# Attention groups: where own blocks, the halo and the gating stand among the score buffers

## What was changed

Score buffers now hold groups and halo steps only, in strict turn. Within each slot the own and the adjacent block are moved to the first two places of one group, chosen by a rule. The halo step stands at place 20 of each head instead of last. Gate scores, mask transposes and modulation rows use an output bank that no slot uses at the time, in parts: at fixed places of the head, with waits of the next user of that bank. The quarter of an own block in which every key is later than every query is left out of scores, bias, values and, where it stands first, of the exponential; the bias table shrinks from 640 to 388 columns. The 13 VectorE steps of gating become 16 and are spread over other places. The halo's eight bias additions become one.

```diff
+        GOPS = 16
+        HALO_AT = 20
+        place = lambda gi: gi if gi < HALO_AT else gi + 1
+
+        first_unit = [sum(4 * s + 4 for s in range(n)) for n in range(9)]
+        fin_at = {1} | {place((first_unit[s + 1] - 1) // 3) + 2 for s in range(7)}
+        near_group = []
+        for s in range(8):
+            ok = [g for g in range((first_unit[s] + 2) // 3, 48) if 3 * g + 1 < first_unit[s + 1] - 1]
+            near_group.append(0 if s == 0 else next(g for g in ok if place(g) - 1 not in fin_at | {HALO_AT}))
+        slot_id = lambda h, s: 9 * h + (s if s < 5 else s + 1)
...
+                far = [n for n in range(4 * s + 2)]
+                own_b, at = 4 * s + 3, 3 * near_group[s] - first_unit[s]
+                seq = [(n, "far") for n in far[:at]] + [(own_b, "own"), (own_b - 1, "adj")] + [(n, "far") for n in far[at:]]
+                units += [(s, n, kind, slot_id(h, s), i == 0, i == len(seq) - 1) for i, (n, kind) in enumerate(seq)]
             groups = [units[i:i + 3] for i in range(0, len(units), 3)]
-            for gi, us in enumerate(groups + [None]):
-                it = dict(kind="grp" if us else "halo", h=h, gi=gi, units=us, e=n_exp, unit0=n_unit, bias0=n_bias, gate=None, ada=None)
-                n_exp += 1
+            groups.insert(HALO_AT, None)
...
+                it["lo"] = 128 if us and us[0][2] == "own" else 0
...
+        GATE_PE = {17: "a", 19: "b", 42: "Ta", 44: "Tb", 46: "Tc"}
+        GATE_DVE = {18: (0,), 19: (1,), 24: (2,), 25: (3,), 26: (4,), 27: (5,), 32: (6,), 33: (7,), 34: (8, 9), 35: (10,), 36: (11, 12), 43: (13,), 45: (14,), 46: (15,)}
+        ROW_HEADS = (2, 3, 4, 5)
+        ADA_PE = {33: 0, 35: 1}
+        ADA_DVE = {33: 0, 37: 1}
...
+                    if kind == "own":
+                        o, q0, nq = (256, 0, 256) if ktl == 0 else (128, 128, 128)
+                    else:
+                        o, q0, nq = ktl * 256, 0, 256
+                    mm = e.matmul(bank(3 * sp + i, nq, off=o), lhsT=Kaug[hb_][0:96, kt * 128:(kt + 1) * 128],
+                                  rhs=Qaug[hb_][0:96, s * 256 + q0:s * 256 + q0 + nq], start=True, stop=True)
...
+        def tensor_slot_free(e, h, slot):
+            if slot >= 2:
+                e.wait_ge(fin_s, slot - 1)
+            if slot % 9 == 5 and h < 7:
+                e.wait_ge(gv_s, GOPS * (h + 1) + 2)
+            if slot % 9 == 8 and h in ROW_HEADS:
+                e.wait_ge(arow_s, 2 * h - 2)
...
+                    mm = e.matmul(bank(out_bank(slot), nq, off=q0), lhsT=Vaug[hb_][:, 2 * n + ktl, :], rhs=pf[:, 512 * i + o:512 * i + o + nq],
...
+        def tensor_ada(e, h, c):
+            i = h - 2
+            zb = out_bank(9 * h + 6)
+            if c == 0:
+                e.wait_ge(fin_s, 9 * h + 7)
+                e.wait_ge(ada_s, 8 * i + 8)
+            else:
+                e.wait_ge(arow_s, 2 * i + 1)
+            e.matmul(bank(zb, parts=1), lhsT=onesm[:, 0:1], rhs=aacc[:, c * 512:(c + 1) * 512], start=True, stop=True).then_inc(adamm_s, 1)
...
+        def tensor_between(e, h, p):
+            if h < 7 and p in GATE_PE:
+                part = GATE_PE[p]
+                if part == "a":
+                    e.wait_ge(fin_s, 9 * h + 4)
+                elif part == "Ta":
+                    e.wait_ge(fin_s, 9 * h + 8)
+                if part in ("a", "b"):
+                    tensor_gate1(e, h + 1, part, out_bank(9 * h + 5))
+                else:
+                    tensor_gateT(e, h + 1, part[1], out_bank(9 * h + 7))
+            if h in ROW_HEADS and p in ADA_PE:
+                tensor_ada(e, h, ADA_PE[p])
 
         def tensor_attention(e):
             e.wait_ge(km1_s, 1)
-            tensor_gate1(e, 0, psum[:, 6 * 512:6 * 512 + 544], None)
+            tensor_gate1(e, 0, "a", 6)
+            tensor_gate1(e, 0, "b", 7)
             tensor_gate_tail(e)
+            e.wait_ge(sg_s, n_sg)
+            e.wait_ge(ct_s, n_ct)
+            e.wait_ge(hT_s, NPOS)
+            e.wait_ge(p_s, len(p_no))
+            for i in range(3):
+                tensor_gateT(e, 0, "abc"[i], i)
             behind = []
...
+            for it in items:
+                tensor_scores(e, it)
+                behind.append(it)
+                if len(behind) > 2:
+                    tensor_pv(e, behind.pop(0))
+                tensor_between(e, it["h"], it["p"])
...
-                e.activation(out=pf[:, 0:n], in_=psum[:, it["sp"] * 1536:it["sp"] * 1536 + n], func=AF.Exp).then_inc(ex_s, 1)
+                e.activation(out=pf[:, lo:n], in_=psum[:, sp * 1536 + lo:sp * 1536 + n], func=AF.Exp).then_inc(ex_s, 1)
...
-                sf = psum[:, sp * 1536: sp * 1536 + 992].rearrange("p (k q) -> p k q", q=16)
-                tn = Tnear[:, h, 0:512].rearrange("p (k q) -> p k q", q=256)[:, :, 254:256]
-                for sl in range(8):
-                    v = sf[:, 8 * sl + 4:8 * sl + 6, 2 * sl:2 * sl + 2]
-                    tt = e.tensor_tensor(out=v, in0=v, in1=tn, op=ALU.add)
-                tt.then_inc(bias_s, 1)
+                sf = psum[:, sp * 1536 + 64:sp * 1536 + 64 + 1040].rearrange("p (s r) -> p s r", r=130)[:, :, 0:32].rearrange("p s (k q) -> p s k q", q=16)[:, :, :, 0:2]
+                tn = Tnear[:, h, 384:388].rearrange("p (k q) -> p k q", q=2).unsqueeze(1).to_broadcast([128, 8, 2, 2])
+                e.tensor_tensor(out=sf, in0=sf, in1=tn, op=ALU.add).then_inc(bias_s, 1)
...
-                    e.tensor_tensor(out=bank(bk), in0=bank(bk), in1=Tnear[:, h, 0:512], op=ALU.add).then_inc(bias_s, 1)
+                    e.tensor_tensor(out=bank(bk, 384, off=128), in0=bank(bk, 384, off=128), in1=Tnear[:, h, 0:384], op=ALU.add).then_inc(bias_s, 1)
...
+                h, p = it["h"], it["p"]
+                vector_bias(e, it)
+                behind.append(it)
+                if len(behind) > 2:
+                    n_pvslot = vector_fins(e, behind.pop(0), n_pvslot)
+                if h < 7:
+                    for op in GATE_DVE.get(p, ()):
+                        vector_gate(e, h + 1, op, out_bank(9 * h + (5 if op < 2 else 7)))
+                if h in ROW_HEADS and p in ADA_DVE:
+                    vector_mod_row(e, h, ADA_DVE[p])
```

More of the change, by code:

```diff
@@ L170, in build_nc @@
         Vaug0 = T2([64, 128], BF16)
-        Tnear = T2([8, 640], F32)
+        T2([2016], F32)
+        Tnear = T2([8, 388], F32)
         Vld = T2([64 * 64], BF16)
-        cmask = T2([640], F32)
+        T2([252], F32)
+        cmask = T2([388], F32)
         rb31 = T2([8], F32)
@@ L742, in build_nc @@
             for s in range(8):
-                own_b = 4 * s + 3
-                seq = [(0, "far"), (own_b, "own"), (own_b - 1, "adj")] + [(n, "far") for n in range(1, own_b - 1)]
-                units += [(s, n, kind, 8 * h + s + h, i == 0, i == len(seq) - 1) for i, (n, kind) in enumerate(seq)]
+                far = [n for n in range(4 * s + 2)]
+                own_b, at = 4 * s + 3, 3 * near_group[s] - first_unit[s]
+                seq = [(n, "far") for n in far[:at]] + [(own_b, "own"), (own_b - 1, "adj")] + [(n, "far") for n in far[at:]]
+                units += [(s, n, kind, slot_id(h, s), i == 0, i == len(seq) - 1) for i, (n, kind) in enumerate(seq)]
             groups = [units[i:i + 3] for i in range(0, len(units), 3)]
-            for gi, us in enumerate(groups + [None]):
-                it = dict(kind="grp" if us else "halo", h=h, gi=gi, units=us, e=n_exp, unit0=n_unit, bias0=n_bias, gate=None, ada=None)
-                n_exp += 1
+            groups.insert(HALO_AT, None)
+            for p, us in enumerate(groups):
+                it = dict(kind="grp" if us else "halo", h=h, p=p, units=us, e=len(items), unit0=n_unit, bias0=n_bias)
+                it["sp"] = it["e"] % 2
                 n_unit += len(us) if us else 1
@@ L752, in build_nc @@
                 it.update(unit1=n_unit, bias1=n_bias)
+                it["lo"] = 128 if us and us[0][2] == "own" else 0
                 items.append(it)
[L754 to L766, removed]
+        n_exp = len(items)
+        head_end = {h: 49 * h + 49 for h in range(8)}
+        GATE_PE = {17: "a", 19: "b", 42: "Ta", 44: "Tb", 46: "Tc"}
[3 more added lines that the diff above has]
+        ADA_DVE = {33: 0, 37: 1}
         qk_s, bias_s, ex_s, pv_s, pvslot_s, rden_s, fin_s = (
@@ L778, in build_nc @@
         mods_out, mod2_in, ada2c_in, g2c_in = (sem(n) for n in ("mods_out", "mod2_in", "ada2c_in", "g2c_in"))
[L780 to L789, removed]
         out_bank = lambda slot: 6 + slot % 2
@@ L840, in sync_attention @@
             for it in items:
[L841 to L849, removed]
+                h, p = it["h"], it["p"]
+                if p == 3 and h < 7:
+                    sync_head(e, h + 1)
+                if h in ADA and p % 4 == 1 and 5 <= p <= 33:
+                    sync_ada(e, h, (p - 5) // 4)
+                if p == 2 and 3 <= h <= 6:
+                    sync_mod_row(e, h - 3)
+                if p == 5 and h == 6:
                     sync_mod_cols(e)
```

(123 more changed lines are left out.)

89 lines of the change are left out of this document (20 added, 69 removed).

## The computation

```
gate  = q . mean(k of block n)             # blocks before the query's own
sel   = top 3 blocks of gate
logit = q.k/8 + bias[bucket(qpos - kpos)]  # own block (causal) and selected blocks
out   = softmax(logit) @ v
```

## Where the time went without the edit

| | before |
|---|---|
| time, median of 3 runs | 1964.59 us (lowest 1953.41) |
| the profiled execution's own time | 1963.58 us |
| its span on the slowest core | 1962.0 us |
| TensorE matmul busy | 1696.3 us (86%) |
| ScalarE busy | 1030.2 us (53%) |
| VectorE busy | 986.2 us (50%) |
| first and last exponential of attention start at | 625.6 and 1260.9 us |

### Profiler output for the unedited kernel

How to read it: one execution, slowest core, us unless ns; L and a number is a source line. 1 busy time by engine, 2 the same in 40 slices (tenths; PEclk the granted TensorE clock), 3 DMA queues, 4 the chain that set the end, 5 groups by cost and what they waited for, 6 DMA issues and landing times.

```text
span 1962.0 us, 38043 instructions; the slowest of 8 cores (1929.6 to 1962.0 us)
## 1 busy us (share of the span) xinstructions
PE 1696.3 (86%) x13982; PEld 1195.1 (61%) x13982; DVE 986.2 (50%) x1798; ACT 1030.2 (53%) x1157; POOL 607.6 (31%) x545
## 2 busy tenths in 40 slices
PE   0788988988886989899898999878677999999999
PEld 0445655555554777677777777634335888887444
DVE  3555654655444444635455343234445888887111
ACT  1344544544442888879788898712234555554000
POOL 0443433433333035728450000022221454534000
PEclk9999999999997999999999999979888999999999
DMA  9974344353427031422312107213443545452543
GB/s 251 187 169 121 106 111 123 99 141 107 124 68 201 2 97 40 135 71 65 103 34 50 50 2 156 63 49 93 135 110 73 63 54 60 54 61 33 134 108 97
DMA packets 163373, 186.37 MB, mean 95 GB/s; under 512 B 63796, under 2 KB 125620, under 8 KB 160440
## 3 DMA queue, kind: packets, MB, share of 16 engines
q1 hardware_dynamic: 103704, 153.91, 27.9%
q0 software_dynamic: 59488, 30.02, 12.3%
HBM read 169.75 MB, written 44.14 MB: 109 GB/s over the span
## 4 chain that ended last, share of the span: by engine, by line
PE 57%; DVE 14%; DMA 7%; issue 7%; ACT 7%; POOL 6%; SPq 1%; DVEq 0%; ACTq 0%; POOLq 0%
PE psum L1593 15%; PE psum L939 12%; PE psum L963 10%; PE psum L1628 8%; DVE arena L644 5%; POOL arena L723 5%; ACT arena L1028 5%; PE psum L1335 3%; DMA SGS<-arena 3%; PE psum L438 2%; DVE arena L652 2%; DMA arena<-ada_w 2%; DVE arena L630 2%; PE psum L1374 1%; PE psum L1376 1%
## 5 line engine op out<-in xcount | busy, mean ns | idle before, releaser
L1028 ACT ACTIVATE arena<-psum 128x1536 bf16<-128x1536 f32 x392 | 534.6, 1458 | 101.7 <-PE psum L939 71.7
L939 PE MATMUL psum<-arena 96*128 96x256 bf16 x2304 | 321.7, 276 | 62.5 <-ACT arena L1028 54.2
L1593 PE MATMUL psum<-arena 128*128 128x258 bf16 x2816 | 316.9, 276 | 8.4 <-ACT arena L1395 5.2
L963 PE MATMUL psum<-arena 128*128 128x256 bf16 x2304 | 322.0, 276 | 0.0
L438 PE MATMUL psum<-arena 128*128 128x512 bf16 x1312 | 300.8, 382 | 17.1 <-DVE arena L644 10.1
L1593 PEld LDWEIGHTS psum<-arena 128*128 128x128 bf16 x2816 | 277.4, 99 | 47.0 <-issue 8.7
L939 PEld LDWEIGHTS psum<-arena 96*128 96x128 bf16 x2304 | 206.2, 98 | 135.7 <-issue 85.6
L963 PEld LDWEIGHTS psum<-arena 128*128 128x128 bf16 x2304 | 227.2, 99 | 31.3
L438 PEld LDWEIGHTS psum<-arena 128*128 128x128 bf16 x1312 | 124.9, 98 | 165.3 <-issue 33.6
L1639 ACT ACTIVATE arena<-psum,arena 128x512 f32<-128x512 f32 x176 | 136.2, 776 | 147.9 <-PE psum L1593 138.2
L1628 PE MATMUL psum<-arena 128*128 128x512 bf16 x704 | 152.1, 379 | 1.7 <-DVE arena L1664 1.7
(11 more groups left out here) (141 smaller groups left out, 1798.0 us busy)
## 6 DMA issues: line engine op xcount, KB each, us to landing
arena<-xw SPq DMA_DIRECT2D x64, 512.0 KB, 4.1
arena<-ada_w SPq DMA_DIRECT2D x32, 512.0 KB, 3.9
arena<-wup POOLq DMA_DIRECT2D x44, 256.0 KB, 5.2
arena<-ada_w SPq DMA_DIRECT2D x8, 1024.0 KB, 24.4
arena<-w_in POOLq DMA_DIRECT2D x8, 1024.0 KB, 38.5
VS<-arena SPq DMA_DIRECT2D x16, 512.0 KB, 5.3
KS<-arena SPq DMA_DIRECT2D x16, 512.0 KB, 5.1
SGS<-arena SPq DMA_DIRECT2D x8, 1024.0 KB, 9.0
```

What stands on the lines that cost most here:

```text
L939: mm = e.matmul(bank(3 * sp + i, 256, off=ktl * 256), lhsT=Kaug[hb_][0:96, kt * 128:(kt + 1) * 128], rhs=Qaug[hb_][0:96, s * 256:(s + 1) * ...
L963: mm = e.matmul(bank(out_bank(slot), 256), lhsT=Vaug[hb_][:, 2 * n + ktl, :], rhs=PT[n_e % 3][:, 2 * i + ktl, :], start=first and ktl == 0 ...
L1028: e.activation(out=pf[:, 0:n], in_=psum[:, it["sp"] * 1536:it["sp"] * 1536 + n], func=AF.Exp).then_inc(ex_s, 1)
L1593: mm = e.matmul(bank(step_pair[j] * 2 + i, 258), lhsT=W[:, k, which * 128:(which + 1) * 128], rhs=h2T[:, k, 2 * st_ + i, :], start=k == 0, ...
```

## Measured

Change in run time: -2.9%.

The kernel after takes 1902.9 us (median of four runs, 1894.77 to 1906.24), 0.971 of the time before, 95% interval 0.9635 to 0.978. Two of the four runs of the kernel before (2086.28 and 2122.28 us) were disturbed by a lower granted clock on some cores and are left out of the ratio; in the experiments, stage times of the two kernels marked * are those of the four cores of the undisturbed die. Against the two other runs before, 1953.41 and 1964.59 us (mean 1959.0), the gain is 56 us, by the interval 43 to 72.

The account below looks back on a forecast made before the run. The attention stage, about 635 us, was taken as the bound, with stalls beyond a balanced TensorE and ScalarE. Savings of 42 us idle, 7 quarter and 6 clock made 55 us, giving 1908 us, range 1880 to 1940.

Parts of the forecast that it names:

- The time: Whole kernel: 1908 us, range 1880 to 1940; faster by over 2% given 0.76.
- The rest is stalls: Attention stage: about 70 us per head needed with halo steps, 79 taken; the remainder is ScalarE and TensorE idling.
- the stalls as a matter of biases behind reciprocals: Attention stage: own and adjacent blocks go first in one group, away from groups in which a reciprocal falls.
- The prediction's one example: Attention stage: a 1.76 us reciprocal holds VectorE when a bias is due; exponential 1.84 us late, next scores wait 1.81.
- Some 20 us of idle time ahead of the scores will stay: TensorE before scores: of 62.5 us idle, some 20 stay (64 biased groups, 0.3 us each), so 42 go.
- The quarter saves two half-width matmuls of 0.05 us per block, some 7 us: TensorE, own blocks: leaving out the quarter saves two half-width matmuls of about 0.05 us each, some 7 us in all.
- The clock: TensorE matmuls after idle time: the granted clock no longer falls, saving about 6 us.
- The sum: Attention stage: 42 us of idle time, 7 from the quarter and about 6 from the clock make 55 us.
- New waits in TensorE's stream could eat the gain: Waits on gating and output banks cost 1-2 us each; gain shrinks to 5 us or turns, about 1970; slower over 2%: 0.04.

Follow-up runs that it names:

- the two kernels marked: Order alone changed in the kernel before: stage 603.3 us; and the changed kernel with no avoidance of reciprocals: stage 587.1 us.

## Looking back

### Why the prediction was right in the sum, and wrong in its terms

The main cause of the outcome is shown: the attention stage got shorter by 52 us (629.8 to 577.5 us from the first to the last exponential) because TensorE hardly waits any more for exponentials that come late: ahead of the score matmuls it idled 9.7 us for ScalarE where it was 54.2, 44.5 of the 58 us between the two slowest cores. Another 15 us are TensorE's own busy time in the stage (578.6 and 563.7 us); by the medians of eight cores the two are 43 and 11. Three moves did it. Starting from the kernel before, the new order of the blocks alone took the stage to 603.3 us; gating, modulation rows and halo moved alone took it to 604.2; both together to 592.5; and the quarter left out on top, to 577.5.

Two steps of the prediction failed. It put the stalls down to biases that wait for reciprocals, and gave the moving of gating, rows and halo no price: alone it was worth 26 us, as much as the order (27). And it sized the left-out quarter at 7 us of TensorE's matmuls: it was worth 15.0, of which the matmuls made 2.5. That the sum came out all the same is luck, as the terms below show.

- **The time.** 1908 us and a gain of 56 were forecast; 1902.9 us was measured, 56 less than the 1959.0 us that the runs of 1953.41 and 1964.59 us before make on average. The forecast's base of 1964.59 us was one of these two, and sound.
- **The rest is stalls.** Right. The prediction read a bound of about 70 us a head beside the 79 taken, and the heads now take 71.1 us from halo to halo where no modulation row falls, and 73.1 where one does. The steady state was read rightly too: twelve matmuls every 1.32 to 1.35 us, and in the kernel before nine exponentials in 12.20 us, one every 1.34. The Trainium skill, ScalarE: Activation LUTs, section "What ACT_TABLE_LOAD costs", gives 186 ns plus 0.833 ns a column for an instruction with immediate scale and bias, and an overlap of about 93 ns between neighbours: 1466 ns for 1536 columns, and 1372 from one to the next. The trace agrees on the length, with means of 1462 to 1467 ns, and not on the pace: the nine start 1341 ns apart, an overlap of some 125. For 1408 columns the page gives 1359 where the trace has 1344.
- **The step that left one cause out of the reckoning: the stalls as a matter of biases behind reciprocals.** The prediction's one example was such a stall, and it took gating and rows as things that "no longer take a score buffer" in half a sentence, with no price. Alone, these and the halo are worth as much as the order, 26 us against 27. What they cost showed in the trace before: heads from halo to halo took 75.9 us with neither gating nor rows, 76.8 to 78.6 with gating, and 79.4 to 82.6 with both. With the order alone changed the same heads take 71.1, 73.6 and about 76 to 84: the order gives some 5 us in each of the first two kinds of head, and the 2.5 us and more that gating and rows cost stay. Keeping off reciprocals is only a part of what the order gives: in the changed kernel, with the own blocks put first but not kept away from reciprocals, the stage took 587.1 us, 10 more.
- **Some 20 us of idle time ahead of the scores will stay.** 12.0 stayed, 9.7 of them for ScalarE. Of the 62.5, 5.9 were a single wait ahead of the first scores, not a stall in the stage, which the prediction did not take apart. Most of the 64 biased groups now pass without the 0.3 us that was allowed for: the scores wait for ScalarE 24 times, at most 1.8 us. But the order and the moves alone did not bring it there: with the quarter computed, 26.7 us stayed.
- **The quarter saves two half-width matmuls of 0.05 us per block, some 7 us.** This term was mis-sized, and on the wrong engine. The quarter was worth 15 us, its matmuls 2.5 alone, its exponential 5.3, its bias 7.5. With two score buffers a biased group is a chain in series (scores, bias, exponential, then the scores that reuse the buffer), and each step that got shorter counts: 0.13 us of bias and 0.12 of exponential in each of 64 groups.
- **The clock.** 6 us were put down to matmuls that no longer run slow after a gap. The granted clock of the stage, in stretches of 10 us, lacks 10.3 us of full clock before and 3.8 after by the medians of the cores (14.4 and 3.8 on the two slowest): as an estimate, 6 us, or 11 on the slowest. So the term was right in kind, and on a median core in size. It is a part of the 11 to 15 us by which TensorE's busy time fell; the narrower matmuls are another, 1.6 us when they were put back alone (565.2 and 563.6, medians).
- **The sum.** 42 of idle time and 6 of the clock made 48 without the quarter; with order and moves but the quarter computed, the stage was 37 us shorter. The quarter made up 8 of the missing 11, with 15.0 where 7 was forecast. The forecast's 55 and the stage's 52 are close because one term was too large and the other too small.
- **New waits in TensorE's stream could eat the gain.** They did not: with order and moves both in place, nothing but 0.7 us of TensorE's idle time ahead of the scores ends on the gating's copies.

What stays open: how the 26 us of the moved side work divide among gating, rows and halo, and whether the score buffers, VectorE's time or the halo's place counts most. These were not tried one by one. The trace says that the rows gave little: a head with a row still takes 2.0 us more than one without (73.1 and 71.1), where it took 2.5 more before (medians of 80.9 and 78.4).

### What to carry to other kernels

Where two buffers go round a ring of engines, price each item on the ring by the whole ring's time for it: a half-idle VectorE's 0.13 us counted in full, 64 times, while the matmuls, on the busiest engine, counted for a third as much. Side work on the ring's engines and in its buffers cost as much here as a bad order, so give it a price of its own. And do not add up parts that remove the same stall: 26 and 27 us alone made 37 together, so a part has one price alone and another behind the rest (27 and 12 us for the order here, with the quarter computed in both).

### What was not expected of the hardware

A reciprocal of 64 x 256 from the output bank takes VectorE 1.755 us, four times the multiply of the same size that follows it (0.422 us). A bias that falls due behind it comes late: in the kernel before, one exponential was 1.84 us late for that. The bias shows its own size: 128 x 512 took 0.697 us, 128 x 384 0.565, and 128 x 128 0.29, about 0.15 us and 1.06 ns for each column, as worked out from the first and last.

A step of the gating on VectorE (128 x 544) took 0.72 us, and 2.68 us while GpSimd ran a sum of two tiles of 128 x 1024; with the order alone changed, biases stood behind such steps, and one exponential came 5.23 us late. So work on GpSimd, as these times suggest, can reach a ring that it has no part in.

The attention stage scatters less than the whole: in the execution with bias and exponential of the quarter put back, two cores took 1943 us and the other six 1894.5 to 1910.3, while their stages all lay between 587.7 and 591.5 us. Parts of a change are better weighed there.
